# Neighbourhood attention in blocks of 4 by 16 queries, its bias tables built inside the projection, and differential attention with V stationary

## What was changed

- The stage of the bias tables is gone. The projection stage builds compact tables (32 key columns for 16 query columns, three forms: left edge, middle, right edge): ScalarE's queue loads and mirrors the rows, TensorE turns them with three products, VectorE copies them, and five transfers write them out.
- A neighbourhood step now takes 4 rows by 16 columns of queries of two heads, again 128 steps. The keys are 11 rows by 32 columns (352; 96 steps), or 8 rows by 32 (256; the 32 steps of the first and the last row group). GpSimd makes the split queries for a whole head pair at a time and a masked copy of the table; V is loaded by column block in 16 transfers for a head pair, the table in 8, K and Q in two pieces each; the output is scaled in one operation and stored in two halves of 8 transfers.
- Differential attention keeps 128 queries a step, but the product with V waits for two blocks: V is stationary and 256 query columns of the transposed map move. The output comes out transposed; ScalarE copies it, TensorE turns it back with two transposes for two blocks, ScalarE scales it. All steps of both stages are unrolled.
- The output projection reads its input from two tensors instead of one.

```diff
...
-NA_KEYS = KH * GRID_W
+RB = 4
+CB = 16
+NCB = GRID_W // CB
+KCOLS = 2 * KW
+MID_ROWS = RB - 1 + KH
+TAB_ROWS = RB + KH
+KEY_COL = [min(max(CB * n - KW // 2, 0), GRID_W - KCOLS) for n in range(NCB)]
+TAB_OF = [0] + [1] * (NCB - 2) + [2]
...
@@ def project
...
+            def table_rows():
+                act.wait_ge(pad_filled, 1)
+                rows = na_rpb.rearrange("l h r c -> (l h r) c")
+                for v, (lo, hi) in enumerate(((NEAR, FAR), (NEAR, NC), (0, FAR))):
+                    act.dma_start(pad[:, v, SIDE + lo:SIDE + hi], rows[:, lo:hi]).then_inc(pad_in, 16)
+                act.wait_ge(pad_in, 16 * 3)
+                act.dma_start(rpb_rows, pad[:, :, :].rearrange("p v c -> p (v c)")).then_inc(pad_out, 16)
+                act.wait_ge(pad_out, 16)
+                act.wait_ge(squares, TILES)
+                for h in range(NA_HEADS):
+                    for v, first, wide, at in ((0, 0, ALL, 0), (1, CB, CB, ALL), (2, CB, CB, ALL + CB)):
+                        seen = bass.AP(rpb_rows.tensor, h * NR * 3 * WIDTH + v * WIDTH + first,
+                                       [[1, CB], [3 * WIDTH, NR], [1, wide]])
+                        act.dma_start(tab[h * CB:(h + 1) * CB, :, at:at + wide], seen).then_inc(mirrored, 16)
...
+                if c == TAB_AT - 1:
+                    table_rows()
+                if c == TAB_AT + 2:
+                    table_out()
+            act.wait_ge(tab_out, 16 * 5)
...
+            for part in range(3):
+                dve.wait_ge(tab_turned, part + 1)
+                dve.tensor_copy(tab[:, part * NR // 3:(part + 1) * NR // 3, :].rearrange("p r c -> p (r c)"),
+                                turned[:, part, 0:NR // 3 * SPAN]).then_inc(tab_ready, 1)
...
+                if c == TAB_AT + 1:
+                    pe.wait_ge(mirrored, 16 * 3 * NA_HEADS)
+                    pe.wait_ge(mirror_ready, 2)
+                    pe.wait_ge(lo_ready, 2 * TILES)
+                    for part in range(3):
+                        pe.matmul(turned[:, part, 0:NR // 3 * SPAN], mirror[:, :, :].rearrange("p h i -> p (h i)"),
+                                  tab[:, part * NR // 3:(part + 1) * NR // 3, :].rearrange("p r c -> p (r c)"),
+                                  start=True, stop=True).then_inc(tab_turned, 1)
...
@@ def neighbourhood
...
+        q_hi = [m.sb(f"q_hi{i}", [P, NCB, GROUPS, 2, RB * CB], F32R) for i in range(2)]
+        q_lo = [m.sb(f"q_lo{i}", [P, NCB, GROUPS, 2, RB * CB], F32R) for i in range(2)]
+        k_hi = [m.sb(f"k_hi{i}", [P, ROWS, GRID_W], F32R) for i in range(2)]
+        k_lo = [m.sb(f"k_lo{i}", [P, ROWS, GRID_W], F32R) for i in range(2)]
+        v_sb = [m.sb(f"v_sb{i}", [P, GROUPS, NCB, P]) for i in range(2)]
+        table = [m.sb(f"table{i}", [P, 3, TAB_ROWS, KCOLS]) for i in range(2)]
+        inside = [m.sb(f"inside{i}", [P, 3, MID_ROWS, KCOLS]) for i in range(2)]
...
+        def unit(n):
+            return n // UNITS, n % UNITS // NCB, n % NCB
+        def key_rows(g):
+            first = min(max(RB * (g - 1), 0), ROWS - KH)
+            return first, KH if g in (0, GROUPS - 1) else MID_ROWS
+        def key_blocks(g):
+            rows = key_rows(g)[1]
+            return [(k, min(RB, rows - RB * k) * KCOLS) for k in range((rows + RB - 1) // RB)]
...
+                for c in range(2):
+                    sp.dma_start(chunk(k_st, c), chunk(k_dram[h], c)).then_inc(k_loaded[c], 16)
+                    sp.dma_start(chunk(q_st, c), chunk(q_dram[h], c)).then_inc(q_loaded[c], 16)
+                for hh in range(2):
+                    for r in range(RB):
+                        sp.dma_start(table[h % 2][hh * DH + r * CB:hh * DH + (r + 1) * CB, :, :, :],
+                                     na_tab[2 * h + hh, :, :, RB - 1 - r:RB - 1 - r + TAB_ROWS, :]).then_inc(table_loaded[h % 2], 16)
+                for n in range(NCB):
+                    for r in range(RB):
+                        sp.dma_start(v_sb[h % 2][r * KCOLS:(r + 1) * KCOLS, :, n, :],
+                                     v_dram[h, r, KEY_COL[n]:KEY_COL[n] + KCOLS, :, :]).then_inc(v_loaded[h % 2], 16)
...
+                for half in range(2):
+                    sp.wait_ge(o_ready, h * UNITS + (half + 1) * HALF)
+                    for hh in range(2):
+                        for r in range(RB):
+                            us = slice(half * HALF, (half + 1) * HALF)
+                            sp.dma_start(o_na[r, :, us, h * P + hh * DH:h * P + (hh + 1) * DH],
+                                         o_all[hh * DH + r * CB:hh * DH + (r + 1) * CB, us, hh * DH:(hh + 1) * DH]
+                                         ).then_inc(o_stored[half], 16)
...
+            def queries(h, c):
+                rows = slice(*CHUNKS[c])
+                groups = slice(rows.start // RB, rows.stop // RB)
+                def piece(t, hh, n):
+                    return t[h % 2][hh * DH:(hh + 1) * DH, n, groups, hh, :].rearrange("p g (r i) -> p g r i", i=CB)
+                def raw(hh, n):
+                    whole = q_st[hh * DH:(hh + 1) * DH, :].rearrange("p (g r n i) -> p n g r i", r=RB, n=NCB, i=CB)
+                    return whole[:, n, groups, :, :]
+                done = 2 * NCB * (2 * h + c)
+                pool.wait_ge(q_loaded[c], 16 * (h + 1))
+                for hh in range(2):
+                    pool.wait_ge(q_hi_ready, done + NCB * hh)
+                    for n in range(NCB):
+                        pool.tensor_copy(piece(q_hi, hh, n), raw(hh, n)).then_inc(q_hi_ready, 1)
+                for j, hh in enumerate((1, 0)):
+                    pool.wait_ge(q_hi_ready, done + 2 * NCB)
+                    pool.wait_ge(q_lo_ready, done + NCB * j)
+                    for n in range(NCB):
+                        pool.tensor_tensor(piece(q_lo, hh, n), raw(hh, n), piece(q_hi, hh, n).bitcast(F32),
+                                           ALU.subtract).then_inc(q_lo_ready, 1)
+            def inside_rows(h):
+                pool.wait_ge(table_loaded[h % 2], 16 * 2 * RB * (h // 2 + 1))
+                pool.wait_ge(masked, 5)
                 pool.sem_inc(ticks, 1)
+                pool.tensor_tensor(inside[h % 2][:, :, :, :], table[h % 2][:, :, 0:MID_ROWS, :],
+                                   outside[:, :].unsqueeze(1).unsqueeze(3).to_broadcast([P, 3, MID_ROWS, KCOLS]), ALU.add
+                                   ).then_inc(inside_ready, 1)
...
+            def scores(n):
+                h, g, blk = unit(n)
+                first, rows = key_rows(g)
+                late = g * RB + RB > EARLY_ROWS
+                pe.wait_ge(q_lo_ready, 2 * NCB * (2 * h + 1 + late))
+                pe.wait_ge(zeroed[h % 2], 4)
+                pe.wait_ge(k_lo_ready, 2 * h + 1 + (first + rows > EARLY_ROWS))
+                if n >= 2:
                     pe.wait_ge(biased, n - 1)
+                out = s_ps[:, n % 2, 0:rows * KCOLS]
+                hi, lo = (q[h % 2][:, blk, g, :, :].rearrange("p a q -> p (a q)") for q in (q_hi, q_lo))
+                k_of = lambda k: k[h % 2][:, first:first + rows, KEY_COL[blk]:KEY_COL[blk] + KCOLS]
+                pe.matmul(out, hi, k_of(k_hi), start=True, stop=False)
+                pe.matmul(out, hi, k_of(k_lo), start=False, stop=False)
+                pe.matmul(out, lo, k_of(k_hi), start=False, stop=True).then_inc(s_ready, 1)
+            def turn(n):
                 pe.wait_ge(exped, n - 1)
+                if n >= 4:
                     pe.wait_ge(t_copied, n - 3)
+                for k, keys in key_blocks(unit(n - 2)[1]):
+                    t = pe.transpose(t_ps[0:keys, n % 2, k * P:(k + 1) * P], probs[(n - 2) % 4][:, k * P:k * P + keys], ident[:, :])
                 t.then_inc(t_ready, 1)
+            def values(n):
+                b = (n - 3) % 2
+                h, g, blk = unit(n - 3)
+                first = key_rows(g)[0] // RB
                 pe.wait_ge(t_copied, n - 2)
+                pe.wait_ge(v_loaded[h % 2], 16 * RB * NCB * (h // 2 + 1))
+                if n >= 5:
+                    pe.wait_ge(o_ready, n - 4)
+                blocks = key_blocks(g)
+                for k, keys in blocks:
+                    mm = pe.matmul(o_ps[:, b, 0:P], t_sb[b][0:keys, k * P:(k + 1) * P], v_sb[h % 2][0:keys, first + k, blk, :],
+                                   start=(k == 0), stop=(k == len(blocks) - 1))
                 mm.then_inc(pv_done, 1)
...
@@ def differential
...
+        a_t = [m.sb(f"a_t{i}", [P, TILES, 2, P]) for i in range(2)]
+        ot_sb = [m.sb(f"ot_sb{i}", [P, 2 * P]) for i in range(2)]
...
+            for n in range(LAST):
+                fn(n, n % 2, n // QB, n % QB)
...
+                m = n - 2
+                act.wait_ge(t_ready, m * CH + g + 1)
+                if m >= 4:
+                    act.wait_ge(pv_slots, (m // 2 - 1) * SLOTS)
+                act.activation(a_t[m // 2 % 2][:, 4 * g:4 * g + 4, m % 2, :], t_ps[:, g % 2, :].rearrange("p (k q) -> p k q", q=P),
```

(189 more changed lines are left out.)

561 lines of the change are left out of this document (211 added, 350 removed).

## The program it belongs to

```python
def neighbourhood_attention(q, k, v, rpb):   # 8 heads of 64
    ...
    def row(r):
        rs = jnp.clip(r - kh // 2, 0, rows - kh)              # kh = 8 key rows
        ...
        k_b = k_rows[:, :, kcol]                              # 32 key columns for 16 query columns
        ...
        s = jnp.einsum('bnqhd,brnjhd->bhnqrj', q_r, k_b).astype(jnp.float32)
        s = jnp.where(mask, s + bias[None], -jnp.inf)         # 16 key columns of each query count
        pr = jax.nn.softmax(s, axis=(-2, -1))
        o = jnp.einsum('bhnqrj,brnjhd->bnqhd', pr.astype(v.dtype), v_b)

def differential_attention(q, k, v, lam, slopes):   # 4 heads, two maps of 64, V of 128
    ...
        s = jnp.einsum('bqhcd,bkhcd->bhcqk', q_i, k).astype(jnp.float32)
        s = s - slopes[:, None, None, None] * dist
        pr = jax.nn.softmax(s, axis=-1)
        a = pr[:, :, 0] - lam * pr[:, :, 1]
        return jnp.einsum('bhqk,bkhe->bqhe', a.astype(v.dtype), v)

# h += W_out [NA ; Diff]; then expert-choice MoE, a gated embedding and a final norm
```

## Where the time went without the edit

| | |
|---|---|
| time, median of 3 | 3300.84 us (3300.16 to 3303.57) |
| profiled execution | 3305.64 us, span 3303.7 us |
| TensorE busy | 3051.9 us (92%) |
| VectorE, ScalarE, GpSimd busy | 1634.1, 1361.7, 923.4 us |
| bias tables, first instruction to the next stage's first load | 574.46 to 603.88 us |
| neighbourhood attention, first load to the next stage | 603.88 to 900.28 us |
| differential attention, to the next stage | 900.28 to 1508.47 us |

### Profiler output for the unedited kernel

One profiled execution on the slowest core, in us unless ns is written; L12 is line 12 of the kernel. 1 busy time (PEld: TensorE's weight loads), 2 busy tenths in 40 slices (PEclk: granted clock), 3 DMA queues, 4 the chain that ended last, 5 costly groups with the idle time before them and its releaser, 6 DMA issues. The chain is left out here.

```text
span 3303.7 us, 56520 instructions
## 1 busy us (share of the span) xinstructions
PE 3051.9 (92%) x19637; PEld 2649.4 (80%) x19637; DVE 1634.1 (49%) x3010; ACT 1361.7 (41%) x1942; POOL 923.4 (28%) x1022
## 2 busy tenths in 40 slices
PE   6999999699789999994999679999999999999798
PEld 5888887588768888884778579989999989999587
DVE  5111111466577777773443655555555555556244
ACT  4000000477567777773222334433444434445232
POOL 1311110355367777772211310000100001100000
PEclk9999999799999999997999879999999999999899
DMA  4222211533254444433333446666765666766332
GB/s 150 83 74 74 74 61 49 160 119 94 65 178 142 142 155 129 136 123 117 129 118 112 153 144 201 207 209 203 215 221 190 215 204 204 220 211 229 109 133 84
DMA packets 296436, 481.74 MB, mean 146 GB/s; under 512 B 40702, under 2 KB 227070, under 8 KB 286078
## 3 DMA queue, kind: packets, MB, share of 16 engines
q1 hardware_dynamic: 277886, 442.43, 39.7%
q0 software_dynamic: 9216, 33.56, 4.4%
q10 hardware_dynamic: 9216, 4.20, 0.4%
HBM read 386.10 MB, written 94.04 MB: 145 GB/s over the span
## 5 line engine op out<-in xcount | busy, mean ns | idle before, releaser
L2138 DVE TENSOR_TENSOR ex_w_lo<-gate_w_st,ex_w_hi 128x2048 fp32r<-128x2048 f32 x192 | 440.1, 2293 | 350.0 <-ACT ex_w_hi L2074 350.0
L2239 PE MATMUL ex_gu_ps<-ex_xt_hi,ex_w_hi 128*128 128x256 f32 x2048 | 574.2, 280 | 15.6 <-PE ex_y_ps L2260 11.0
L2241 PE MATMUL ex_gu_ps<-ex_xt_hi,ex_w_lo 128*128 128x256 f32 x2048 | 574.1, 280 | 0.0
L2240 PE MATMUL ex_gu_ps<-ex_xt_lo,ex_w_hi 128*128 128x256 f32 x2048 | 573.9, 280 | 0.0
L2074 ACT ACTIVATE ex_w_hi<-gate_w_st 128x2048 fp32r<-128x2048 f32 x192 | 367.5, 1915 | 319.2 <-PE ex_y_ps L2260 173.7
L2239 PEld LDWEIGHTS ex_gu_ps<-ex_xt_hi,ex_w_hi 128*128 128x128 f32 x2048 | 386.3, 189 | 22.5 <-issue 22.5
L2241 PEld LDWEIGHTS ex_gu_ps<-ex_xt_hi,ex_w_lo 128*128 128x128 f32 x2048 | 386.2, 189 | 0.0
L2240 PEld LDWEIGHTS ex_gu_ps<-ex_xt_lo,ex_w_hi 128*128 128x128 f32 x2048 | 386.1, 189 | 0.0
L362 PE MATMUL pr_out<-pr_h_hi,pr_w_all 128*128 128x512 f32 x1024 | 321.5, 393 | 14.4 <-DVE pr_h_lo L291 8.5
L1116 DVE CUSTOM_DVE_ANT_0 df_probs<-df_s_ps,df_bias,df_nmax 128x512 f32<-128x512 f32 x384 | 272.1, 747 | 114.8 <-PE df_s_ps L1171 91.4
L2059 POOL DMA_INDIRECT h_res<-ex_y,ex_tokens_out x32 | 51.0, 1595 | 983.2 <-DVE ex_y L2171 935.5
(11 more groups left out here) (258 smaller groups left out, 5865.5 us busy)
## 6 DMA issues: line engine op xcount, KB each, us to landing
df_bias<-alibi SPq DMA_DIRECT2D x64, 1024.0 KB, 5.0
gate_w_st<-in_w_gate SPq DMA_DIRECT2D x64, 1024.0 KB, 5.2
gate_w_st<-in_w_up SPq DMA_DIRECT2D x64, 1024.0 KB, 5.4
gate_w_st<-in_w_down SPq DMA_DIRECT2D x64, 1024.0 KB, 5.0
feat_t<-pr_stage SPq DMA_DIRECT2D x64, 256.0 KB, 2.4
pr_wst<-in_w_in SPq DMA_DIRECT2D x12, 1024.0 KB, 6.3
pr_xt<-in_x SPq DMA_DIRECT2D x16, 512.0 KB, 4.1
v_tok<-pr_stage SPq DMA_DIRECT2D x32, 256.0 KB, 2.0
```

Source lines behind the costliest of these rows:

```text
L2138: dve.tensor_tensor(w_lo[r][:, :], w_st[r][:, :], w_hi[r][:, :].bitcast(F32), ALU.subtract).then_inc(wlo_ready, 1)
L2239: pe.matmul(dst, hi[:, k, cols], xt_hi[:, k, :], start=(k == 0), stop=False)
L2240: pe.matmul(dst, hi[:, k, cols], xt_lo[:, k, :], start=False, stop=False)
L2241: mm = pe.matmul(dst, lo[:, k, cols], xt_hi[:, k, :], start=False, stop=(k == KB - 1))
```

## A guess before measuring

TensorE was taken to bound both attention stages. The terms -28 (table stage), -70 (neighbourhood steps), +1 (prologue and last store) and +4 (differential tail) sum to -93, with some micro-gains 3205 us, range 3165 to 3240.

## Timing with the edit

Faster: a run takes 2.7% less time than it did.

The changed kernel takes 3211.21 us (median of 4, 3209.51 to 3220.68) against 3302.2 us: a ratio of 0.9732, 95% interval 0.972 to 0.9744. The forecast was 3205 us, range 3165 to 3240. The profiled execution took 3210.59 us, its span is 3208.9 us.

What follows compares the result with a forecast made beforehand.

Steps and rivals of the forecast that it cites:

- The removal of the table stage: Before the neighbourhood stage: the bias-table stage of 29.4 us goes, about 1 us of TensorE moves into the projection; -28 us.
- The steps: Neighbourhood stage: 96 middle steps fall from 2.02 to about 1.50 us, 32 edge steps to about 1.1.
- The neighbourhood steps together: Neighbourhood stage: 128 x 2.02 = 259 us becomes 179, with 10 taken back for GpSimd's query splitting and new waits; -70 us.
- the 189 us forecast: Neighbourhood stage: the 179 us priced for all 128 steps, with 10 us taken back for GpSimd's splitting and new waits.
- The prologue: Start of the neighbourhood stage: many more loads there cost +4 us.
- the last store: End of the neighbourhood stage: half of the last store goes earlier, -3 us.
- V stationary: Differential stage: half the weight loads but the same columns, so 0 in the blocks, and +4 us in the tail.
- Unrolling: Differential stage: unrolled loops give back about the 0.1 us a block that turning the output back adds.
- paced at 2.4 us by GpSimd's pieces: Slower rival, neighbourhood stage: descriptors and GpSimd's query pieces set the step, differential block grows 1 us; about 3385 us.
- the passes of 256 columns did not take 0.12 us: Faster rival, differential stage: passes of 0.12 us let the block fall towards ScalarE's work; near 3125 us.
- ScalarE's share: Differential stage, faster rival: ScalarE's work in a block, 6.4 us of exponentials and copies, about 7.7 with small operations.

## Afterwards

### Why the prediction held, and which of its terms were off

The main cause of the measured gain of 91 us is fewer columns and passes on TensorE in the neighbourhood stage. That stage became 60.5 us shorter; its middle step fell from 2.02 to 1.50 us. With the score columns, the transpose and the V product of 512 keys put back on TensorE alone, the middle step took 2.04 us and the stage was 44 us longer, at 3260 us in all. So the relief of ScalarE, VectorE and GpSimd, which this kernel kept, does not give the short step by itself; whether the step of 1.50 us needed it too was not run. The second cause is the stage of the bias tables, 28.2 us; that one is read from the two traces, and no run put the stage back.

Term by term:

- The removal of the table stage was put at 28 us, with its work absorbed by the projection. The stage after it begins 28.2 us earlier (603.88 and 575.69 us), and the projection's last stores move by 1.2 us (565.95 to 567.12). Right.
- The steps were priced from TensorE's columns and passes (a transpose is one pass in the trace, a product with V two): 1.50 us with 352 keys, about 1.1 with 256. The trace has 1.50. It has 1.02 to 1.04 for edge steps behind one another and 1.15 to 1.37 where the two kinds are interleaved. Right.
- The neighbourhood steps together were forecast to shrink by 70 us, with 10 us taken back for GpSimd and new waits. This is the term that was mis-sized. From the first to the last step's first score product the time fell by 56 us, from 268.0 (616.5 to 884.5) to 211.7 us (589.2 to 800.9). Two errors partly cancelled. The start had been taken as 128 times 2.02 = 259 us, where the trace had 268: most of the rest lies at the three changes of head pair, where single steps took up to 4.48 us. And the new waits were far larger. ScalarE waited 29.7 us in two pieces for parts of the distance table, which belongs to the next stage's bias and is made during this one. GpSimd makes these parts in its program order, behind the query pieces of a whole head pair, and ScalarE takes them in its own, ahead of the next exponential. TensorE then stood still for 15.9 and about 12.5 us. With the parts made at once and taken in steps 8 to 15, the kernel took 3193 us, 0.9667 (0.9651 to 0.9683) of the kernel before, and the span from first to last step was 188.8 us. The stage was 22.8 us shorter, so this order of work cost about 23 us. That the span then equals the 189 us forecast, 10 us of waits included, owes something to luck: no single wait had been worked out. The Trainium skill, TensorE: Matmul & The Clock Gate, section Part 1 (Architectural detail), has the queues of ScalarE and VectorE as strict first in, first out. The trace agrees: ScalarE's queue stood 16.30 us at the distance part, up to 608.64 us, while the scores that its next exponential takes had been ready since 592.0 us.
- The prologue was put at +4 us and the last store at -3. The first score product came 13.5 us after the stage's first load, 12.6 before: +0.9. From the last step's first score product to the next stage it took 10.8 us for 15.8: -5. Small terms, both in the favourable direction.
- V stationary was put at nothing in the blocks and +4 us in the tail. A pass of 256 float32 columns was forecast at 0.21 us; four took 0.87 us (1003.01 to 1003.88), 0.22 each, against 0.11 for one of 128. So the same columns take the same time either way. With V stationary the blocks of the differential stage took 562.6 to 564.4 us in three kernels, with V moving and the steps unrolled 564.4: halving the weight loads gained nothing clear of the scatter. The two recorded passes of 0.22 us for 256 columns make 1.7 ns a column, where, in the kernel with the score columns put back, the split fp32r products of 512 columns start 0.23 to 0.24 us apart, 0.46 ns a column. The Trainium skill, FP8 and Floating Point Precision, section TensorE Precision Notes, counts four passes through the array for true float32; the ratio of 3.7 agrees roughly. The tail grew by 4.6 to 4.8 us. After the last transposes 20 long passes are left (4.48 us), where 16 short ones were (2.01 us), and behind them come the copy of the output and the two transposes that turn it back.
- Unrolling was put at "about what turning back costs". It was worth more: with V moving as before, taking the 64 steps out of the loop alone shortened the blocks from 571.3 to 564.4 us, 0.11 us a block. So the shorter blocks are the unrolling's. Together with the tail the stage gained 4.5 us where a loss of 4 was forecast.

The terms summed to -93, and the traces have -94.9 between the two spans. That they lie so close is in part luck. The 22.8 us of unforeseen standstill were met by about 24 us in the other direction: 9 for the start that was taken too short, 3 in the prologue, 2 in the last store, 8.5 in the differential stage and 1.7 in the rest. The two strong alternatives fell: the step is not paced at 2.4 us by GpSimd's pieces (1.50 us in the trace), and the passes of 256 columns did not take 0.12 us. ScalarE's share, which was to pace the block in that case, had been put at 7.7 us; in the trace before it is busy 443 us over the 64 blocks, 6.9 each.

Once the distance work is out of the way, TensorE is still busy for only 9.51 us of the 16 from 594 to 610. It waits 4.75 us, put down to the load of V, and 1.75 us for VectorE, which clears tiles up to 601.20 us ahead of the scores that TensorE needs. Up to 606 us the granted clock is 0.50, and the first middle steps start 2.16 us apart, where those after a later change of head pair start 1.16 apart at 1.00. What a different order of the clears would give was not run.

### What to carry to other kernels

Where an engine is full, price a change in its columns and passes: it gave the new middle step within 0.01 us, and it put swapping the stationary operand at nothing in the blocks, where no gain clear of the scatter was found. When work is moved from every step into a few long batches on a helper engine, look at what else stands in that engine's queue: an unrelated part, with a consumer that holds up the critical engine, now waits for the whole batch. A sum of steps should start from the span that the trace shows, not from steps times the steady pace. A gain of 2 us in one stage of one trace means little until the same stage has been compared in several.

### What the runs showed of the hardware

A loop can cost TensorE time even where it is busy 99% of a window: the same differential stage is 7 us shorter unrolled (564.4 for 571.3 us from the first to the last score product of 64 blocks). It need not: in the neighbourhood stage of the kernel before, the steps inside the loop start 2.02 us apart like those outside it. Which instructions of the loop cost the time was not looked into.

In the standstill from 594 to 610 us the granted clock was 0.50, the lower level of 1.2 GHz. In the window from 640 to 656 us of the kernel with the distance work moved, where TensorE never paused, it was 1.00. A standstill costs more than itself: after the second one the clock was 0.50 up to 656 us, and the first step took 2.80 us for 1.50.
